# Scatters of a retrieval kernel: from a deal by TensorE's progress to a window of three semaphores

### What is the reference?

```python
best, pos = lax.top_k(cand, PEER_TOPK)                       # 8 heads x 16 picks per token
expert_idx = jnp.take_along_axis(cand_idx, pos, axis=-1)
gates = jax.nn.softmax(best, axis=-1).astype(h.dtype)
...
u = expert_u[i_blk]
vv = expert_v[i_blk]
act = jax.nn.gelu(jnp.einsum('td,tkd->tk', h_blk, u), approximate=False)
return jnp.einsum('tk,tkd->td', act * g_blk, vv)
```

### What was edited?

Every scatter raises one of three semaphores in turn, and waits until the scatter three before it has landed. The holds by TensorE's progress are taken out of the loop. A head that follows a head of the same block waits for the last two scatters as well. The gate loads wait for the three semaphores instead of one for each block. The new constants are used only in the two functions of the deal, which the loop no longer calls.

```diff
-EARLY_CELLS, PAIR_CELLS, LATE_CELLS = 155, 216, 13
+IN_FLIGHT = 3
+EARLY_CELLS, PAIR_CELLS, LATE_CELLS = 155, 208, 21
...
-        scattered = [sem(f"scattered{b}") for b in range(DENSE)]
+        scattered = [sem(f"scattered{i}") for i in range(IN_FLIGHT)]
...
                 b, h, k = CELLS[cell]
+                if cell >= IN_FLIGHT:
+                    pool.wait_ge(scattered[cell % IN_FLIGHT], 16 * (cell // IN_FLIGHT))
                 if k % HEAD_PICKS == 0:
                     pool.wait_ge(scat_ready, PH * b + h + 1)
-                    if h >= 1:
-                        pool.wait_ge(scattered[b], 16 * HEAD_PICKS * h)
+                    if h >= 1 and CELLS[cell - 1][0] == b:
+                        for i in range(1, IN_FLIGHT):
+                            pool.wait_ge(scattered[(cell - i) % IN_FLIGHT], 16 * ((cell - i) // IN_FLIGHT + 1))
                 nc.gpsimd.indirect_dma_start(out=gate_cells,
                                              out_offset=bass.IndirectOffsetOnAxis(ap=scat_idx[:, b, k:k + 1], axis=0),
-                                             in_=scat_gate[:, b, k:k + 1], in_offset=None).then_inc(scattered[b], 16)
+                                             in_=scat_gate[:, b, k:k + 1], in_offset=None).then_inc(scattered[cell % IN_FLIGHT], 16)
...
             for cell in range(sent, NPICK * DENSE):
-                if EARLY_CELLS <= cell < EARLY_CELLS + PAIR_CELLS:
-                    pool.wait_ge(prod_done, product_due(cell))
-                elif tile_due(cell) > tile_due(cell - 1):
-                    pool.wait_ge(quarter_used, first_expert + tile_due(cell))
                 scatter(cell)
...
-                    for b in range(DENSE):
-                        sc.wait_ge(scattered[b], 16 * NPICK)
+                    for i in range(IN_FLIGHT):
+                        sc.wait_ge(scattered[i], 16 * len(range(i, NPICK * DENSE, IN_FLIGHT)))
```

More of the change, by code:

```diff
@@ L85, in tile_due @@
         return FIRST_SCATTER + max(0, cell - first) * (PAIR_FIRST - FIRST_SCATTER) // (EARLY_CELLS - first)
-    return PAIR_END + (cell - EARLY_CELLS - PAIR_CELLS) * 3 // LATE_CELLS
+    return PAIR_END + (cell - EARLY_CELLS - PAIR_CELLS) * 5 // LATE_CELLS
 def product_due(cell):
```

### What does the profiler show before the change?

The page is one execution under the profiler, slowest core; times in us unless marked ns, Lnnn a source line. Parts: engine busy times, 40 slices in busy tenths (PEclk is TensorE's granted clock), DMA queues, the critical chain, the costliest instruction groups (busy, mean ns, idle before and its releaser), DMA issues.

```text
span 1789.4 us, 25762 instructions
## 1 busy us (share of the span) xinstructions
PE 1771.2 (99%) x9402; PEld 1505.5 (84%) x9402; DVE 1256.6 (70%) x2436; ACT 746.2 (42%) x1257; POOL 1036.6 (58%) x771
## 2 busy tenths in 40 slices
PE   9999999999999999999999999999999999999998
PEld 6777768888888888888899999998788888888886
DVE  5334252111678999998877777772699988988886
ACT  5734463222243323233466666653434333333331
POOL 6432413435243366677877777776688877777310
PEclk9999999999999999999999999999999999999999
DMA  5765542325232334444344445445999999999971
GB/s 186 251 210 170 154 145 89 109 92 185 86 95 83 112 128 156 153 135 154 120 153 152 168 148 170 150 162 198 368 382 380 391 391 390 383 364 366 375 265 71
DMA packets 189967, 368.69 MB, mean 206 GB/s; under 512 B 27905, under 2 KB 109953, under 8 KB 189714
## 3 DMA queue, kind: packets, MB, share of 16 engines
q1 hardware_dynamic: 101216, 209.74, 34.3%
q10 hardware_dynamic: 53810, 89.90, 14.1%
q0 software_dynamic: 34816, 67.41, 10.3%
HBM read 305.96 MB, written 61.01 MB: 205 GB/s over the span
## 4 chain that ended last, share of the span: by engine, by line
PE 87%; POOL 6%; DMA 3%; issue 2%; ACT 1%; DVE 1%; SPq 0%; ACTq 0%; DVEq 0%; POOLq 0%
PE bank L563 24%; PE bank L567 23%; PE bank L566 23%; PE bank L930 12%; POOL gate_scratch L521 6%; DMA gate_scratch<-scat_gate,scat_idx 1%; DMA x<-in_x 1%; PE bank L846 1%; PE bank L726 1%; PE bank L699 1%; PE bank L712 1%; PE bank L770 0%; DMA xT_raw<-in_xT 0%; PE bank L779 0%; DMA stage<-in_mix_stream 0%
## 5 line engine op out<-in xcount | busy, mean ns | idle before, releaser
L521 POOL DMA_INDIRECT gate_scratch<-scat_gate,scat_idx x384 | 451.2, 1175 | 164.2 <-issue 77.2
L471 POOL TENSOR_TENSOR w_lo<-stage,w_hi 128x1024 fp32r<-128x1024 f32 (+1 forms) x105 | 248.4, 2386 | 374.2 <-ACT w_hi L1013 341.2
L1013 ACT ACTIVATE w_hi<-stage 128x1024 fp32r<-128x1024 f32 (+1 forms) x284 | 292.4, 1042 | 205.8 <-PE bank L567 182.7
L563 PE MATMUL bank<-x_hi,w_lo 128*128 128x512 f32 (+1 forms) x864 | 336.7, 390 | 1.0 <-issue 0.6
L566 PE MATMUL bank<-x_lo,w_hi 128*128 128x512 f32 (+1 forms) x864 | 334.9, 388 | 0.0
L567 PE MATMUL bank<-x_hi,w_hi 128*128 128x512 f32 (+1 forms) x864 | 334.9, 388 | 0.0
L563 PE MATMUL bank<-w_hi,wt_lo 128*128 128x512 f32 x768 | 299.2, 390 | 2.1 <-DVE wt_lo L1869 2.1
L567 PE MATMUL bank<-w_hi,wt_hi 128*128 128x512 f32 x768 | 299.1, 389 | 0.0
L566 PE MATMUL bank<-w_lo,wt_hi 128*128 128x512 f32 x768 | 299.1, 389 | 0.0
L1617 DVE TENSOR_TENSOR w_lo<-stage,w_hi 128x1024 fp32r<-128x1024 f32 x178 | 217.3, 1224 | 67.1 <-ACT w_hi L1013 66.6
L508 POOL DMA_INDIRECT gat<-in_expert_v,eidx x128 | 147.7, 1154 | 101.6 <-DVE bank L1601 70.9
(11 more groups left out here) (287 smaller groups left out, 3134.4 us busy)
## 6 DMA issues: line engine op xcount, KB each, us to landing
stage<-in_expert_uT SPq DMA_DIRECT2D x128, 512.0 KB
stage<-in_expert_v SPq DMA_DIRECT2D x128, 512.0 KB
stage<-in_mix_stream SPq DMA_DIRECT2D x84, 512.0 KB
gate_scratch<-zeros SPq DMA_DIRECT2D x32, 768.0 KB, 7.5
act<-activation_scratch ACTq DMA_DIRECT2D x32, 768.0 KB, 11.8
gates<-gate_scratch ACTq DMA_DIRECT2D x32, 768.0 KB, 18.9
activation_scratch<-act_out_a ACTq DMA_DIRECT2D x64, 256.0 KB, 2.0
activation_scratch<-act_out_b ACTq DMA_DIRECT2D x64, 256.0 KB
```

Source lines behind the costliest of these rows:

```text
L471: nc.gpsimd.tensor_tensor(w_lo[:, slot, 0:width], stage[:, slot % STAGE, 0:width], w_hi[:, slot, 0:width], ALU.subtract).then_inc(split_do ...
L521: nc.gpsimd.indirect_dma_start(out=gate_cells, out_offset=bass.IndirectOffsetOnAxis(ap=scat_idx[:, b, k:k + 1], axis=0), in_=scat_gate[:, ...
L563: ins = mm(dst, l_lo, r_hi, start=first, stop=False)
L1013: act_f(w_hi[:, slot, 0:width], stage[:, slot % STAGE, 0:width], ACT.Copy).then_inc(hi_done, 1)
```

### How long did it take before?

| | before |
|---|---|
| time, median of 3 (lowest to highest) | 1791.82 us (1790.72 to 1792.4) |
| the profiled execution | 1791.15 us, its span 1789.4 us |
| PE busy | 1771.2 us (99% of the span) |
| VectorE busy | 1256.6 us (70%) |
| ScalarE busy | 746.2 us (42%) |
| GpSimd busy | 1036.6 us (58%) |
| scatters (L521) on GpSimd | 384, 451.2 us, mean 1175 ns |
| gate loads (L1281) | 32, median 18.9 us from issue to landing |
| granted TensorE clock | 0.999 of full speed |

### What happened to the run time?

The edit cost 2.0% of the run time.

With the change the kernel takes 1828.99 us (median of 8 runs, 1826.34 to 1833.19) against 1792.13 us before: 36.9 us slower, a ratio of 1.0204, 95% interval [1.0192, 1.0217]. That it is slower is clear of the noise; whether it is slower by a full 2% is not, as the interval reaches to both sides. The profiled execution took 1831.69 us, its span 1829.9 us.

A forecast was written before the change was run, and what follows sets the result against it. TensorE bounds the kernel. Scatters start at 630.5 us; 383 x 1.59 us plus 27.7 us of drains end them at 1267 us, 18 us later, so 1792 + 18 = 1810 us; range 1789 to 1838 us.

The forecast's parts named there:

- What ends the path: Where TensorE first uses the scattered gates: earlier scatter end wins about 2.1 us, 0.1%; later end delays TensorE one for one.
- What the holds were worth: GpSimd's waits for TensorE's progress: 11.9 us for L567; 129 for L930 average 0.34 us, so removing those frees little.
- The size of the window's cost: GpSimd's scatters under a window of three: 1.59 us on average instead of 1.51 us, ending at 1267 us, 18 us later.
- 27.7 us of drains: GpSimd's waits for earlier scatters, at nine heads that follow a head of the same block: 27.7 us, staying as before.
- The prediction's own line for 1.64 us: Alternative scatter cadence on GpSimd: 1.64 us for each scatter would give a kernel time of 1829 us.
- the way to 1790 us: Strongest opposite case: landings mostly under 4.5 us, cadence 1.5 us, scatters end about 12 us earlier, TensorE's 2.1 us vanish.
- The return of a scatter: From drain waits of 3.46 us and 1.147 us issues: about 4.6 us, so three under way give one per 1.54 us.

### Why was the prediction wrong in its size?

The main cause of the 36.9 us is the window of three: while the expert weights are loaded, a scatter mostly needs over 5 us to land, three issues take about 4.2 us, and GpSimd stands still until the load is over, about once in every pair of tiles (61.4 us of waits for landing between 890 and 1200 us, 5.1 us before). The last scatter starts 36.1 us later, and the gate load stands behind it in ScalarE's stream, so TensorE waits 39.7 us in place of 2.1 us. With the holds by TensorE's progress taken out and no window the kernel took 1789.98 us, so the window and its semaphores alone cost 39.0 us. With a window of four and nothing else different the kernel took 1789.28 us; with the window of three and half of the weight loads left out in the pairs, 1802.46 us, which gives back 26.5 of the 36.9 us.

**What ends the path: right.** The prediction said that an earlier end of the scatters is worth 2.1 us at most and a later one costs TensorE as much as it is late. Without holds and window the last scatter started at 1239.0 us, with a window of four at 1245.3 us, instead of 1249.2 us: 1789.98 and 1789.28 us against 1792.33 us (the kernel before, over all its runs), 2.3 and 3.0 us less, each with 2.1 us inside its interval. With the change the last scatter of the profiled execution started 36.1 us later and the span was 40.5 us longer: one for one, and on top 1.6 us of a longer gate load and 2.8 us of a lower clock (below).

**What the holds were worth: right.** The prediction said that taking away the holds by TensorE's progress frees little. With the holds taken away alone the kernel took 1789.98 us, a ratio of 0.9985 [0.9975, 0.9995].

**The size of the window's cost: wrong, and this is the step that failed.** The prediction summed 383 intervals of 1.59 us and 27.7 us of drains, to an end at 1267 us and 1810 us in all. Measured, with the same drains taken off, the interval is (1285.3 - 630.6 - 27.7) / 383 = 1.637 us. That is 0.047 us more for each, 18 us in all. The prediction's own line for 1.64 us, 1829 us, is the time that came. In a sum over 383 equal steps a hundredth of a microsecond is 3.8 us, and the 1.59 us was an estimate with no row that held it to that. The drains came about as forecast (25.0 us); what was too small is the wait that the window adds. In the pairs of tiles a scatter went out every 310 / 184 = 1.68 us, drains included, and behind them every 1.26 us; the way to 1790 us that the prediction named, landings mostly under 4.5 us, did not come.

**The return of a scatter: half right.** The prediction took 4.6 us from GpSimd's waits at drains and treated it as nearly constant, with bursts that bind a little harder. It isn't one. With the DMA engines at rest the last scatter needed 2.12 us, in the trace of before as well, and there the window let one through every 1.26 us; under a weight load the one issued at 1063 us needed 5.25 us, and 5.2 us is the median of the landings in the chain between 890 and 1200 us. A window has to be priced stretch by stretch: it was free in one state and stopped GpSimd in the other. The Trainium skill (DMA: Bandwidth & Descriptors, "Anatomy of one DMA — SWDGE (gpsimd) path") gives about 2.0 us as the fixed cost of a DMA that GpSimd issues, most of it the confirmation of the write. The quiet scatter's 2.12 us agrees with that. In "Latency and other measured facts" the same page of the Trainium skill has the access to HBM at 0.2 us on average and 2 us at high load. An estimate from these two figures, 1.8 us on top of the quiet 2.12 us, is 3.9 us under load: the direction agrees, the 5.25 us measured are more, and the measurement decides.

**Why the loads tell so strongly.** Without a window GpSimd goes on issuing through a load, and a late landing holds up nobody but the next head of the same block (5.1 us of such waits from 890 to 1200 us in the kernel before). With three under way the third issue mostly ends before the first has landed, and nothing makes up for it: in the quiet half of each pair GpSimd sends at its own pace of about 1.3 us and cannot send faster. Hence the arrears add up from pair to pair: 184 scatters went out in that stretch instead of 207. Whether the scatters wait behind the load's packets in the DMA engines themselves or somewhere on the way to memory, the traces don't tell; that is open.

**The clock.** The standstill costs a little more than its length. For 5.5 us after it the granted clock is 0.50, the level of 1.2 GHz. TensorE's timeline after the wait (start, duration, instruction, idle before it):

```profile
1297.53 0.76 PE L563 MATMUL bank<-w_hi,wt_lo 128*128 128x512 f32 x1 [39.67 <-DVE wt_lo L1869]
1298.09 0.63 PE L566 MATMUL bank<-w_lo,wt_hi 128*128 128x512 f32 x1
1298.52 0.63 PE L567 MATMUL bank<-w_hi,wt_hi 128*128 128x512 f32 x1
...
1303.59 0.40 PE L567 MATMUL bank<-w_hi,wt_hi 128*128 128x512 f32 x1
1303.83 0.40 PE L563 MATMUL bank<-w_hi,wt_lo 128*128 128x512 f32 x1
```

Matmuls start 0.43 us apart until 1303 us and 0.24 us apart after it; that is the 2.8 us of busy time that came on top. The prediction left this out. The Trainium skill (TensorE: Matmul & The Clock Gate, "What's actually happening") states that TensorE falls back to 1.2 GHz when it has been idle. The granted clock of 0.50 after 39.7 us without a matmul agrees.

### What carries over to other kernels?

A limit on transfers under way has to cover the return that is usual in the stretch where they run, divided by the interval of the issues: here 5.25 us / 1.3 us = 4.0, and three lost 2% where four lost nothing. That is worked out from this one kernel. The longest returns, up to 8.1 us, need not be covered where there is slack: with four the last scatter started 6.3 us later than without a window, but it landed before ScalarE came to the gate load at about 1248 us, and TensorE waited 0.4 us. Read that return beside the DMA engines' load and not from a quiet place or a mean. And when a chain of many equal steps ends just at the wait that bounds the kernel, a small error for each step decides the result: give a range in the step, not in the sum.

### What did the runs show that was not expected?

A hold that costs 2 us alone can cost 30 us beside another: taking the holds out of the kernel before won 2.3 us, and the kernel with the window of three took 1828.99 us without them and 1858.64 us with them. A sender with no spare pace could not make up the 13 scatters that it was behind by at 890 us; at 1256 us it was behind by 20. And the added semaphore wait before each of 384 scatters is not to be seen: with a window of four the gap between two scatters is 0.30 us as before.
